# Rotary keys projected as token rows and turned on TensorE, with the late gate's sums and one VectorE piece placed behind the attention heads

### What does this kernel compute?

```python
c_act = jax.nn.silu(c)
mod = c_act @ w_mod[layer] + b_mod[layer]                  # (1024) @ (1024 x 6144)
sh1, sc1, g1, sh2, sc2, g2 = jnp.split(mod, 6, axis=-1)

a = hn @ w_kv_a                                            # (256 x 1024) @ (1024 x 192)
c_kv = rms_norm(a[..., :128], kv_norm)
k_rope = rope(a[..., 128:][:, :, None, :], pos)[:, :, 0, :]
kv = (c_kv @ w_kv_b).reshape(B, S, 8, 128 + 128)           # k_nope, v

q = (rms_norm(xn @ w_q_a, q_norm) @ w_q_b).reshape(B, S, 8, 128 + 64)
# block-causal attention over k_nope, k_rope, v; then @ w_o
h = h + g1 * mix
xn = modulate(rms_norm(h, norm_ffn[layer]), sh2, sc2)      # then the top-2 MoE of 16 experts
```

### What was edited?

The 64 rotary columns are multiplied together with the 128 latent columns, as token rows: 16 matmuls of 192 columns in place of 16 of 128 and 16 of 256. ScalarE copies the 64 columns four times over into `kr_s`, and four transposes on TensorE, set between the two halves of the query latents, bring them to the layout of before. The two `gate_sum` of vector 10 move behind the first four of the w_o matmuls, and its two `gate_store` behind the heads and ahead of `mod_main(23)`. VectorE's `mod_main` pieces each move back by two: half 23 is now wholly behind the heads.

```diff
--- before.py
+++ after.py
@@ -307,7 +307,7 @@
-        kr_w = slot(MLA_AT)[:, 2048:4096].rearrange("p (f k n) -> p f k n", f=2, k=KT)
+        kr_s = slot(MLA_AT)[:, 2048:2560].rearrange("p (t f c n) -> p t f c n", t=TT, f=2, c=4)
         qr_w = slot(MLA_AT + 3)[:, 3072:4096].rearrange("p (f k n) -> p f k n", f=2, k=2)
...
@@ -431,7 +431,7 @@
                 kind, n = STREAM[i] if i < N_RET else MLA_ITEMS[i - MLA_AT]
                 s, v = {"mod": (mod_sum, n + 1), "win": (win_done, 2 * n + 2), "wout": (wo_used, n + 1),
-                        "kva": (kr_raw, 1), "qa": (qa_raw, 1), "kvb": (kv_done, 8), "qb": (qb_done, 6),
+                        "kva": (kr_raw, 1), "qa": (kr_raw, 2), "kvb": (kv_done, 8), "qb": (qb_done, 6),
                         "wo0": (wo_used, 4), "wo1": (mix_done, 8)}[kind]
                 if (kind, n) == ("wout", 3):
                     s, v = mix_done, 4
...
@@ -993,15 +993,9 @@
             pe.wait_ge(xn_act, 8)
             for tt in range(TT):
                 for k in range(KT):
-                    ins = pe.matmul(mla_bank[4][:, tt * KVL:(tt + 1) * KVL], hnT[:, k, tok(tt)], kva[:, k, 0:KVL],
+                    ins = pe.matmul(mla_bank[4][:, tt * 192:(tt + 1) * 192], hnT[:, k, tok(tt)], kva[:, k, :],
                                     start=(k == 0), stop=(k == KT - 1))
             ins.then_inc(ck_raw, 1)
-            for f in range(2):
-                pe.wait_ge(rope_w, f + 1)
-                for k in range(KT):
-                    ins = pe.matmul(mla_bank[5][:, f * SEQ:(f + 1) * SEQ], kr_w[:, f, k, :], hnT[:, k, :],
-                                    start=(k == 0), stop=(k == KT - 1))
-            ins.then_inc(kr_raw, 1)
             qa = item("qa", 0)[:, 0:KT * QL].rearrange("p (k n) -> p k n", k=KT)
             pe.wait_ge(xn_dve, 12)
             pe.wait_ge(xn_act, 12)
...
@@ -1009,12 +1003,16 @@
                 for k in range(KT):
                     ins = pe.matmul(mla_bank[6][:, tt * QL:(tt + 1) * QL], xnT[:, k, tok(tt)], qa[:, k, :],
                                     start=(k == 0), stop=(k == KT - 1))
-            ins.then_inc(qa_raw, 1)
-
-            pe.wait_ge(mod_sum, LATE_MOD + 2)
-            pe.wait_ge(kr_mult, 2)
-            gate_sum(10, 0, mla_bank[5])
-            gate_sum(10, 1, mla_bank[3])
+                if tt:
+                    break
+                pe.wait_ge(kr_copied, 2)
+                for f in range(2):
+                    for at in range(TT):
+                        ins = pe.transpose(mla_bank[5][:, f * SEQ + at * P:f * SEQ + (at + 1) * P],
+                                           kr_s[:, at, f].rearrange("p c n -> p (c n)"), ident)
+                ins.then_inc(kr_raw, 1)
+            ins.then_inc(kr_raw, 1)
+
             pe.wait_ge(lat_norm, 2)
             for tt in range(TT):
                 ins = pe.transpose(mla_bank[7][:, tok(tt)], cn[:, tt, :], ident)
...
@@ -1028,8 +1026,6 @@
             kvb = item("kvb", 0)[:, 0:2048].rearrange("p (h n) -> p h n", h=MH)
             pe.wait_ge(ckT_ready, 1)
             for b in range(4):
-                if b == 2:
-                    pe.wait_ge(mod_stored, MOD_STORED[(10, 1)])
                 for j in range(2):
                     ins = pe.matmul(mla_bank[1 + b][:, j * SEQ:(j + 1) * SEQ], kvb[:, 2 * b + j, 0:NOPE], ckT, start=True, stop=True)
                 ins.then_inc(kv_done, 1)
...
@@ -1045,7 +1041,7 @@
             pe.wait_ge(kv_act, 4)
             pe.wait_ge(kv_dve, 4)
             for f in range(2):
-                pe.wait_ge(rope_w, 3 + f)
+                pe.wait_ge(rope_w, 2 + f)
                 for g in range(2):
                     for k in range(2):
                         ins = pe.matmul(mla_bank[5 + f][:, g * SEQ:(g + 1) * SEQ],
...
@@ -1128,6 +1124,10 @@
                         elif tt == 1 and n == 1:
                             ins.then_inc(wo_used, 1)
                         if (i, tt, n) == (0, 0, 0):
+                            pe.wait_ge(mod_sum, LATE_MOD + 2)
+                            gate_sum(10, 0, mla_bank[1])
+                            gate_sum(10, 1, mla_bank[3])
+                        if (i, tt, n) == (0, 0, 1):
                             row_sum(11, mla_bank[6])
                         if (i, tt, n) == (0, 1, 1):
                             row_sum(12, mla_bank[6])
...
@@ -1333,16 +1333,20 @@
             gate_bias(1)
             modulate(2, hnT, 4, MOD_COL[2])
             modulate(2, xnT, 2, MOD_COL[1])
+            act.wait_ge(ck_raw, 1)
             for tt in range(TT):
-                act.wait_ge(ck_raw, 1)
-                A(cn[:, tt, :], mla_bank[4][:, tt * KVL:(tt + 1) * KVL], ACT.Square, accum_out=msq[:, tt:tt + 1]).then_inc(lat_sq, 1)
+                raw = mla_bank[4][:, tt * 192 + KVL:(tt + 1) * 192].rearrange("p (f n) -> p f n", f=2)
+                A(kr_s[:, tt], raw.unsqueeze(2).to_broadcast([P, 2, 4, HALF]), ACT.Copy).then_inc(kr_copied, 1)
             for tt in range(TT):
-                act.wait_ge(qa_raw, 1)
+                A(cn[:, tt, :], mla_bank[4][:, tt * 192:tt * 192 + KVL], ACT.Square, accum_out=msq[:, tt:tt + 1]).then_inc(lat_sq, 1)
+            for tt in range(TT):
+                act.wait_ge(kr_raw, 2)
                 A(qn[:, tt, :], mla_bank[6][:, tt * QL:(tt + 1) * QL], ACT.Square, accum_out=msq[:, 2 + tt:3 + tt]).then_inc(lat_sq, 1)
             act.wait_ge(lat_ms, 2)
             A(root[:, 0:4], var[:, 0:4], ACT.Sqrt).then_inc(lat_root, 1)
             act.wait_ge(lat_turned, 1)
             A(ckT, mla_bank[7][:, 0:SEQ], ACT.Copy, scale=lat_gain[:, 0:1]).then_inc(ckT_ready, 1)
+            act.wait_ge(rope_w, 1)
             for b in (1, 3):
                 act.wait_ge(kv_done, b)
                 A(knT[:, 2 * (b - 1):2 * b, :], mla_bank[b][:].rearrange("p (k s) -> p k s", k=2), ACT.Copy).then_inc(kv_act, 1)
...
@@ -1784,13 +1788,13 @@
             modulate(2, hnT, 4, MOD_COL[2])
             modulate(2, xnT, 2, MOD_COL[1])
             mod_main(20)
-            mod_main(21)
             dve.wait_ge(kr_raw, 1)
             for i in range(2):
                 w = trig[:, 1, i:i + 1, :].to_broadcast([P, 2, SEQ])
                 dve.tensor_tensor(mprod[:, i, :].rearrange("p (f s) -> p f s", f=2),
                                   mla_bank[5][:].rearrange("p (f s) -> p f s", f=2), w, ALU.mult).then_inc(kr_mult, 1)
+            mod_main(21, (0, 1))
             dve.wait_ge(lat_sq, 4)
             dve.tensor_scalar(var[:, 0:2], msq[:, 0:2], 1.0 / KVL, EPS, ALU.mult, ALU.add).then_inc(lat_ms, 1)
...
@@ -1798,22 +1802,21 @@
             dve.wait_ge(lat_root, 1)
             own.step(dve, dve.reciprocal(rstd[:, 0:4], root[:, 0:4]))
             for tt in range(TT):
-                dve.tensor_scalar(cn[:, tt, :], mla_bank[4][:, tt * KVL:(tt + 1) * KVL], rstd[:, tt:tt + 1], None, ALU.mult).then_inc(lat_norm, 1)
+                dve.tensor_scalar(cn[:, tt, :], mla_bank[4][:, tt * 192:tt * 192 + KVL], rstd[:, tt:tt + 1], None, ALU.mult).then_inc(lat_norm, 1)
             for tt in range(TT):
                 dve.tensor_scalar(qn[:, tt, :], mla_bank[6][:, tt * QL:(tt + 1) * QL], rstd[:, 2 + tt:3 + tt], None, ALU.mult).then_inc(lat_norm, 1)
             dve.wait_ge(lat_turned, 2)
             for j in range(2):
                 dve.tensor_scalar(qaT[:, j, :], mla_bank[0][:, j * SEQ:(j + 1) * SEQ], lat_gain[:, 1 + j:2 + j], None, ALU.mult).then_inc(qaT_ready, 1)
-            gate_store(10, 0, mla_bank[5])
-            gate_store(10, 1, mla_bank[3])
             for b in (2, 4):
-                mod_main(22, (b // 2 - 1,))
+                mod_main(21, (b // 2 + 1,))
+                dve.wait_ge(rope_w, 1)
                 dve.wait_ge(kv_done, b)
                 dve.tensor_copy(knT[:, 2 * (b - 1):2 * b, :], mla_bank[b][:].rearrange("p (k s) -> p k s", k=2)).then_inc(kv_dve, 1)
             for b in (1, 3):
                 dve.wait_ge(kv_done, 4 + b + 1)
                 dve.tensor_copy(vm[:, b // 2, 512:1024], mla_bank[(5, 6, 7, 0)[b]][:]).then_inc(kv_dve, 1)
-            mod_main(22, (2, 3))
+            mod_main(22, (0, 1))
             dve.wait_ge(kr_ready, 5)
             for f in range(2):
...
@@ -1822,7 +1825,7 @@
                     w = trig[:, 1, i:i + 1, :].to_broadcast([P, 2, SEQ])
                     dve.tensor_tensor(mprod[:, 2 * f + i, :].rearrange("p (f s) -> p f s", f=2),
                                       mla_bank[5 + f][:].rearrange("p (f s) -> p f s", f=2), w, ALU.mult).then_inc(qr_mult, 1)
-            mod_main(23, (0, 1))
+            mod_main(22, (2, 3))
             for b in (2, 4):
                 dve.wait_ge(qb_done, 2 + b)
                 dve.tensor_copy(qnT[:, 2 * (b - 1):2 * b, :], mla_bank[b][:].rearrange("p (k s) -> p k s", k=2)).then_inc(qb_dve, 1)
...
@@ -1855,7 +1858,9 @@
                 head_scale(hd)
                 if hd + 2 < MH:
                     head_max(hd + 2)
-            mod_main(23, (2, 3))
+            gate_store(10, 0, mla_bank[1])
```

(22 more changed lines are left out.)

### Where does the old version spend its time?

One profiled execution on the slowest core, in us unless ns is written; L12 is line 12 of the kernel. 1 busy time (PEld: TensorE's weight loads), 2 busy tenths in 40 slices (PEclk: granted clock), 3 DMA queues, 4 the chain that ended last, 5 costly groups with the idle time before them and its releaser, 6 DMA issues.

```text
span 901.4 us, 11811 instructions
## 1 busy us (share of the span) xinstructions
PE 849.8 (94%) x4369; PEld 469.9 (52%) x4369; DVE 326.1 (36%) x592; ACT 172.7 (19%) x342; POOL 161.1 (18%) x271
## 2 busy tenths in 40 slices
PE   6999999999999899999999788999799999999994
PEld 3787444444444545545554356864445554554551
DVE  2826765945302212211111158775611112211113
ACT  2100112121102222112211031330322112212111
POOL 0023000000004422112211033200642221111111
PEclk9999999999999899999999899999999999999998
DMA  9989989997479499999999995779699999889994
GB/s 318 387 305 376 375 342 360 341 384 311 189 296 373 193 404 420 421 422 421 421 422 420 341 376 192 282 294 402 241 353 419 419 422 421 354 348 420 422 372 100
DMA packets 70014, 317.29 MB, mean 352 GB/s; under 512 B 10039, under 2 KB 10170, under 8 KB 44366
## 3 DMA queue, kind: packets, MB, share of 16 engines
q1 hardware_dynamic: 61594, 304.42, 84.3%
q0 software_dynamic: 4976, 8.40, 3.8%
q10 hardware_dynamic: 3396, 3.80, 1.4%
HBM read 311.31 MB, written 15.20 MB: 362 GB/s over the span
## 4 chain that ended last, share of the span: by engine, by line
PE 76%; DMA 15%; DVE 4%; ACT 2%; issue 2%; SPq 1%; ACTq 0%; POOL 0%; DVEq 0%; POOLq 0%
PE bank L726 12%; PE bank L908 10%; PE bank L926 10%; PE bank L895 9%; PE bank L767 6%; PE bank L870 5%; DMA h<-outs 5%; PE bank L667 5%; DMA part<-in_moe_w_up 3%; DMA ring<-in_moe_w_up 3%; DMA outs<-arena,row_id 2%; PE bank L1123 2%; PE bank L719 2%; DMA turned<-y 1%; PE bank L1077 1%
## 5 line engine op out<-in xcount | busy, mean ns | idle before, releaser
L1753 DVE TENSOR_TENSOR arena<-bank,arena 128x256 f32<-128x256 f32 x34 | 20.9, 616 | 255.7 <-PE bank L908 255.7
L1506 DVE SCALAR_TENSOR_TENSOR part<-ring,cpad,part 128x1024 f32<-128x1024 f32 x84 | 111.1, 1323 | 3.1 <-DVE part L1506 0.7
L726 PE MATMUL bank<-ring,xnT 128*128 128x512 f32 x256 | 111.2, 592 | 0.0
L895 PE MATMUL bank<-ring,arena 128*64 128x512 f32 x416 | 92.1, 595 | 0.0
L926 PE MATMUL bank<-ring,arena 128*64 128x512 f32 x352 | 81.8, 606 | 2.8 <-issue 2.7
L908 PE MATMUL bank<-ring,arena 128*64 128x256 f32 x704 | 80.3, 381 | 0.8 <-DMA ring<-in_moe_w_up 0.8
L726 PEld LDWEIGHTS bank<-ring,xnT 128*128 128x128 f32 x256 | 48.4, 190 | 59.4 <-issue 59.4
L870 PEld LDWEIGHTS bank<-arena,y 128*128 128x128 f32 x544 | 64.6, 198 | 15.1 <-issue 15.1
L870 PE MATMUL bank<-arena,y 128*128 128x128 f32 x544 | 67.7, 285 | 1.1 <-DVE arena L1714 1.0
L908 PEld LDWEIGHTS bank<-ring,arena 128*64 128x64 f32 x704 | 50.1, 137 | 30.8 <-issue 9.2
L1301 ACT ACTIVATE arena<-bank,modc,scale 128x128 f32<-128x128 f32 x68 | 25.6, 457 | 180.7 <-PE bank L870 180.7
(11 more groups left out here) (330 smaller groups left out, 1069.2 us busy)
## 6 DMA issues: line engine op xcount, KB each, us to landing
ring<-in_w_mod SPq DMA_DIRECT2D x48, 1024.0 KB, 11.7
ring<-in_moe_w_gate SPq DMA_DIRECT2D x48, 1024.0 KB, 17.5
ring<-in_moe_w_down SPq DMA_DIRECT2D x44, 1024.0 KB, 15.8
ring<-in_moe_w_up SPq DMA_DIRECT2D x40, 1024.0 KB, 13.8
ring<-in_ret_w_in SPq DMA_DIRECT2D x24, 1024.0 KB, 8.1
arena<-in_moe_w_down SPq DMA_DIRECT2D x12, 1024.0 KB, 17.3
arena<-in_moe_w_up SPq DMA_DIRECT2D x12, 1024.0 KB, 17.9
arena<-in_moe_w_gate SPq DMA_DIRECT2D x9, 1024.0 KB, 12.4
```

Source lines behind the costliest of these rows:

```text
L726: ins = pe.matmul(pair[tt][:], xnT[:, k, tok(tt)], w[:, k, :], start=(k == 0), stop=(k == KT - 1))
L895: ins = pe.matmul(bank[0][e * 64:(e + 1) * 64, :], xgT[:, k, e * 64:(e + 1) * 64], w(e, k), start=(k == 0), stop=(k == KT - 1))
L1506: ins = dve.scalar_tensor_tensor(o, w[:, k, :], c, o, ALU.mult, ALU.add)
```

### What were the times without the change?

| | |
|---|---|
| time, median of 3 | 904.38 us (901.22 to 905.69) |
| profiled execution | 903.16 us, span 901.4 us |
| TensorE matmul busy | 849.8 us, 94% |
| VectorE busy | 326.1 us, 36% |
| ScalarE busy | 172.7 us, 19% |
| GpSimd busy | 161.1 us, 18% |
| moved by DMA | 317.29 MB, mean 352 GB/s |
| chain that ended last | PE 76%, DMA 15%, DVE 4% |

### What was expected?

TensorE was taken to set the pace up to the heads, then the late weight backlog holding the router's small transfer: 904.4 plus 6, less a part for the chance of not waiting for it all, gives 909.5 us; range 902 to 913.

### Faster or slower?

The edit cost 0.66% of the run time.

The changed kernel takes 909.84 us (median of 4 runs, 908.32 to 910.26) against 904.17 us (median of 4, 901.22 to 905.69): a ratio of 1.0066, with a 95% interval of 1.0042 to 1.009. It is slower by 5.7 us. The profiled execution took 908.32 us, with a span of 906.6 us.

A forecast was written before the change was run, and what follows sets the result against it.

The forecast's parts named there:

- gain ahead of the heads: Up to the heads, TensorE: rotary products go, wider columns and transposes cost less; first w_o matmul about 5 us earlier.
- late weights that hold up the small transfer for the router: Behind the heads: half 27 starts 6 us later, its roughly 11 MB run to about 636, delaying the transfer into turned.
- the rows were put 6 us late: Transfer into turned, before the router: lands at 637 instead of 631.25, about 6 us late, and everything behind moves along.
- 0.9 us was taken off: Final sum: 904.4 plus 6, less a part for the chance the transfer doesn't wait for all the backlog, gives 909.5.
- The 0.6 us that the key products were to save: Key products, ahead of the heads: no longer waiting for the gate stores saves about 0.6 us.
- The chain behind the heads: VectorE behind the heads: half 23 ends about 607 instead of 600.7, half 25 at 617 instead of 610.8.
- The row sum's own slip: TensorE's row sum of vector 12, reached at 615.9 before, slips about 1 us because half 25 ends late.
- The rows wait for the backlog: Transfer into turned, before the router: comes out only with the weight backlog, so lands about 6 us late, at 637.
- The rival: Transfer takes 12.6 us from issue whatever is queued; only 1 us slip, about 905.5 us; faster 0.12, same 0.35.

### Why was the prediction right?

The prediction was 909.5 us, slower, in a range of 902 to 913; 909.84 us was measured. The path was right: a gain ahead of the heads, given back by late weights that hold up the small transfer for the router. That the middle lies within 0.4 us is in part luck: the rows were put 6 us late and landed 6.9 us late, while the time rose by 5.7 us; and 0.9 us was taken off for the chance that they don't wait for the whole backlog. Times below are of one profiled execution each and, where said, counted from the start of the stage, the first product of the latents (L996).

**The main cause.** The gate stores stand ahead of half 23 on VectorE and wait for sums that TensorE makes only behind the first four w_o matmuls. VectorE idles 7.21 us there, half 23 gives its ring slot back at 605.5 us, and the transfer of half 27, first in SyncE's order, can't start; the DMA engines move next to nothing (11 GB/s and less) from 590 us to 606 us. All the weights behind it then stream until about 634.6 us, where they had ended at about 630, and the small transfer of the scale and shift rows, which the router waits for, is done only when they run out: it takes 17.5 us instead of 12.6 and lands 6.9 us later, counted from the start of the stage. With the down halves issued in the idle stretch, and half 23, half 25 and the row sums just as late, the kernel took 902.83 us and the ratio went from 1.0066 to 0.9998. With half 23 alone put ahead of the gate stores it took 901.2 us.

**The gain ahead of the heads** was put at about 5 us; it is 4.3 us. The products hold: 6.91 us out, 1.63 and 0.44 us in, 4.8 us in all. The 0.6 us that the key products were to save by no longer waiting for the gate stores came too: with the new placement and the old projection, where the granted clock stayed at 1.00, the w_o product started 66.9 us behind the start of the stage instead of 67.5. What the sum had left out is TensorE's clock: the granted clock between 544 and 552 us is 0.75 and 0.82 in the changed kernel and was 1.00. The transposes of the query latents take 1.11 instead of 0.66 us and the key products span 4.34 instead of 3.62 us, 1.2 us in all. First the windows of the changed kernel (the third number from the end is the granted clock) and its key products, then the key products with the placement alone:

```profile
544.00:548.00 4.00, 1.64 (x7) 1.24 (x8) 2.10 (x8) 1.45 (x6) 0.00 (x0) 0.75 1.02 415
548.00:552.00 4.00, 4.00 (x17) 3.39 (x17) 3.36 (x5) 1.12 (x2) 3.55 (x4) 0.82 1.03 416
547.96 4.34 PE L1030 MATMUL bank<-arena,ring 128*128 128x256 f32 x16
```

```profile
552.04 3.62 PE L1028 MATMUL bank<-arena,ring 128*128 128x256 f32 x16
```

**The chain behind the heads** (gate sums, stores, half 23, half 25, row sum) was put at 607 and 617 us for the two halves; the profile, 2.15 us ahead of that of before, has 605.5 and 615.6. From the start of the stage half 23 is 7.0 us later, forecast 6.3. The 607 isn't what its own terms add up to: the w_o start at 595.8, 3.67 us of matmuls, nearly 2 us of sums, 1.2 us of stores and 5.25 us of half 23 give 607.9, 12.1 us behind the w_o start. Measured were 11.3 us, close to the 11.2 of the stated 607, because the first store starts at 598.88, while the sums run until 599.7. The slip in the sum and the overlap that it left out cancel each other, which is luck; the remaining 0.7 us is what the gain ahead of the heads fell short by.

**The row sum's own slip** was put at 1 us and measured 2.0 us from the start of the stage. Half 25 ended 84.6 us behind it and not 83.7, and in the kernel before TensorE had reached this sum at 82.7. The slip doesn't count: with the expert weights held back until the rows were in, TensorE waited the same 2.51 and 1.98 us ahead of its row sums, and the kernel took 899.33 us, a ratio of 0.9958. Work on TensorE that is late by 2 us is hidden where TensorE waits 8.73 us afterwards for the same rows.

**The rows wait for the backlog.** This was the step that carried the sign, argued from one coincidence: in the kernel before, the rows landed about 1.3 us behind the end of the weight traffic. The rival, that the transfer takes its 12.6 us from issue whatever is queued, is out: it took 17.5 us behind a longer backlog, 10.7 us behind a shorter one, and 2.4 us at most where the expert weights were held back. In detail it isn't a strict queue. The rows' 260 packets do go in between the weights', 28 in 4 us beside 237; at that rate they would need 37 us, so 173 of them are left when the weights end. The Trainium skill, DMA: Bandwidth & Descriptors, section Queues, rings and completion order, states that each DMA engine goes round between the queues that have work, and takes a whole packet of several descriptors from one before it turns to the next. The trace agrees that both queues are served side by side, with eight weight records for each small one on average. How much an engine takes in one turn it doesn't show, as the records don't tell the engines apart; the small records start one to three at a time as long as weights flow.

**The sum of the parts.** The new projection without the new placement measured 0.9973, the placement without the projection 1.0093, and their product is the 1.0066 of the change. The intervals (0.995 to 0.9997 and 1.0061 to 1.0126) are wide beside that agreement, but they settle that the placement is the loss. The gain of the projection, about 2.4 us, is hardly clear of no change, and no profile shows where in the kernel it lies.

### What carries over to other kernels?

When an engine's work is moved behind something, ask which buffer it gives back and what stands behind that buffer in the order of transfers: here 7 us of idle VectorE, off the chain, moved 11 MB of weights and with them a transfer of 8 KB that the router needs. Bulk behind a small transfer that something waits for can be held until the small one has landed; with that one wait the changed kernel took 0.4% less than the kernel before. To issue the small transfer ahead of the bulk would serve the same end, but no run did that. And where a queue stands at a slot that isn't free, let transfers whose buffers are free go first; that alone was worth 6.1 us.

### What did the runs show of the hardware?

- A transfer of 2 x 4 KB in pieces of 32 bytes took at most 2.4 us where the other queue ran out within about 1.5 us of its issue, and 17.5 us beside a queue at about 420 GB/s. It passes neither wholly behind the other queue nor at its own pace: between 626 and 630 us 28 of its 260 records went beside 237 of the weights', and 173 came only when the weights ran out.
- TensorE's granted clock fell ahead of the key products in every profile with the new projection: to 0.75 and 0.82 between 544 and 552 us in the changed kernel, after 2.37 us without a matmul. With the placement alone TensorE waited the same 2.37 us ahead of the same transposes and the granted clock stayed at 1.00. What TensorE did before the gap differs between them (12.8 us of products after the start of the stage against 17.7 us), but no run isolates the cause. The price is about 1.2 us: 1.11 and 4.34 us for the two groups instead of 0.66 and 3.62 us.
- In the long wait for the rows the granted clock went down to 0.50 (1.2 GHz) between 635 and 638 us, and again to 0.56 between 656 and 659 us; there four matmuls that only keep TensorE busy (L553) took 2.84 instead of the 1.96 us that they took in the kernel before.
